# Loading and normalising the input by halves of the tokens, with the first four projection tiles formed by halves

## The edit

`X` is loaded by halves of the tokens (all features of 256 tokens in each transfer), the first one ahead of the constants. For each half VectorE adds the eight blocks pairwise down to two, TensorE forms the mean of these two, and of squares which VectorE has partly added likewise. The functions of the norm by halves, `ln2_*`, become `half_*` with a name, and serve both norms. The first four tiles of the input projection are formed over the first half of the tokens, then over the second; the second half's sum of squares stands behind the second of these half tiles. ScalarE does a square root of a constant first; the wait for the parameters moves to the shift.

```diff
             for h in range(2):
-                sp.dma_start(X[:, 4 * h:4 * h + 4], x[h * S:(h + 1) * S].rearrange("(c p) s -> p c s", p=P))\
+                sp.dma_start(X[:, :, HALF[h]], x[:, HALF[h]].rearrange("(c p) s -> p c s", p=P))\
                     .then_inc(x_loaded[h], 16)
+                if h == 0:
+                    sp.dma_start(cstt[:, :], cst).then_inc(constants_loaded, 16)
...
+            def half_mean(name, h):
+                t = A0[f"{name}_{h}"]
+                if t >= 4:
+                    a_read(pe, t - 4)
+                pe.wait_ge(half_summed, 2 * LN[name]["index"] + h + 1)
+                for n in range(2):
+                    mm = pe.matmul(abank(t)[:, 0:H], mean_d, half_sums(h)[:, n], start=(n == 0),
+                                   stop=(n == 1 and name == "ln_in"))
...
+            def half_mean_square(name, h):
+                t = A0[f"{name}_{h}"] + 1
...
+                pe.wait_ge(half_squared, 8 * LN[name]["index"] + 4 * h + 4)
+                for n in range(2):
+                    pe.matmul(abank(t)[:, 0:H], mean_d, SQ[:, 6 + n, HALF[h]], start=(n == 0), stop=False)
+                pe.wait_ge(half_squares, 2 * LN[name]["index"] + h + 1)
+                for n in range(2):
+                    mm = pe.matmul(abank(t)[:, 0:H], mean_d, SQ[:, n, HALF[h]], start=False, stop=(n == 1))
+                mm.then_inc(a_full, 1)
...
-            stats("ln_in")
-            pe.wait_ge(loaded, 32)
-
-            for n in range(19):
-                tile(T0["in"] + n, Xr, norm="ln_in" if n == 0 else None)
+            half_mean("ln_in", 0)
+            half_mean_square("ln_in", 0)
+            half_mean("ln_in", 1)
+            four_by_halves(T0["in"], "ln_in", {(0, 1): lambda: half_mean_square("ln_in", 1)})
+            for n in range(4, 19):
+                tile(T0["in"] + n, Xr)
...
-            act.wait_ge(loaded, 32)
-            norm_act("ln_in")
+            act.activation(stat[:, 52:53], cm("one", 1), ACT.Sqrt, bias=cm("zero", 1))
+            half_square("ln_in", 0)
+            half_deviation("ln_in", 0)
+            half_scale_and_shift("ln_in", 0)
+            half_square("ln_in", 1)
+            half_deviation("ln_in", 1)
+            half_scale_and_shift("ln_in", 1)
...
+            def x_sums(h):
+                dve.wait_ge(x_loaded[h], 16)
+                for j in range(1, 4):
+                    if j > 1:
+                        sync()
+                    ins = dve.tensor_tensor(half_sums(h), pairs(X, 0, h) if j == 1 else half_sums(h), pairs(X, j, h),
+                                            ALU.add)
...
+            x_sums(0)
+            half_centre("ln_in", 0)
+            half_add_squares("ln_in", 0)
+            x_sums(1)
+            half_inverse("ln_in", 0)
+            half_centre("ln_in", 1)
+            half_add_squares("ln_in", 1)
+            half_inverse("ln_in", 1)
             dve.wait_ge(constants_loaded, 16)
-            for h in range(2):
-                dve.wait_ge(x_loaded[h], 16)
-            norm_dve("ln_in")
             dve.wait_ge(loaded, 32)
```

More of the change, by code:

```diff
@@ L67 @@
           ("fatt", 0, 4 * FOX_H), ("fout", 12, 12), ("up1", 44, 0), ("down1", 33, 12)]
-AUX = [("ln_in", 2), ("qrms", 1), ("kvrms", 1), ("uv", 4), ("poolw", 4), ("att", 4 * HEADS1), ("convln", 2), ("ln1", 5),
+AUX = [("ln_in_0", 2), ("ln_in_1", 2), ("qrms", 1), ("kvrms", 1), ("uv", 4), ("poolw", 4), ("att", 4 * HEADS1), ("convln", 2), ("ln1", 5),
        ("route", 1), ("xtok1", 8), ("count", 1), ("slots", 1), ("mout0", 4), ("ln2_0", 2), ("mout1", 4), ("ln2_1", 2),
@@ L188, in build @@
         tok_sum, y_filled = sem("tok_sum"), sem("y_filled")
-        ln2_summed, ln2_centred, ln2_squared, ln2_squares, ln2_scaled, ln2_done = (
-            sem(n) for n in ("ln2_summed", "ln2_centred", "ln2_squared", "ln2_squares", "ln2_scaled", "ln2_done"))
+        half_summed, half_centred, half_squared, half_squares, half_scaled, half_done = (
+            sem(n) for n in ("half_summed", "half_centred", "half_squared", "half_squares", "half_scaled", "half_done"))
         xg_loaded, yo_sent = [sem(f"xg_loaded{n}") for n in range(2)], [sem(f"yo_sent{n}") for n in range(2)]
@@ L370, in norm @@
             total["squared"] += c
-        norm("ln_in", 8, X, X, "ln_in_g", "ln_in_b", "ln_eps")
         norm("qrms", 3, CQ, CQ, "q_norm_g", None, "rms_eps")
@@ L402, in done @@
                 return x_done, 16 * RNORM[name]["index"] + 8 * h + k + 1
-            if name == "ln2":
-                return ln2_done, 8 * h + k + 1
-            return ln_done, norm_done(name, k)
+            return half_done, 16 * LN[name]["index"] + 8 * h + k + 1
         def norm_done(name, k=None):
@@ L424, in twice, with half_sums @@
             return v.rearrange("p (o s) -> p o s", o=1).to_broadcast([P, 2, H])
-        def ln2_sums(h):
+        def half_sums(h):
             return pairs(SQ, 1, 1 - h)
+        LN = {"ln_in": dict(index=0, src=X), "ln2": dict(index=1, src=R)}
         def conv_gate_tile(m):
@@ L471, in _ @@
         def _(sp):
-            sp.dma_start(cstt[:, :], cst).then_inc(constants_loaded, 16)
             for h in range(2):
-                sp.dma_start(X[:, 4 * h:4 * h + 4], x[h * S:(h + 1) * S].rearrange("(c p) s -> p c s", p=P))\
+                sp.dma_start(X[:, :, HALF[h]], x[:, HALF[h]].rearrange("(c p) s -> p c s", p=P))\
                     .then_inc(x_loaded[h], 16)
+                if h == 0:
+                    sp.dma_start(cstt[:, :], cst).then_inc(constants_loaded, 16)
             sp.dma_start(part[:, :], par).then_inc(loaded, 16)
@@ L598, in stats @@
                     for k, v in enumerate(src):
-                        if name == "ln_in":
-                            pe.wait_ge(x_loaded[k // 4], 16)
                         mm = pe.matmul(abank(t)[:, :], ones, v, start=(k == 0), stop=(k == len(src) - 1))
@@ L618, in provisional_mean @@
                 pe.matmul(abank(t)[:, :], mean_p, R[:, 0], start=True, stop=True).then_inc(a_full, 1)
+            def half_mean(name, h):
[6 more added lines that the diff above has]
+                                   stop=(n == 1 and name == "ln_in"))
+                if name == "ln2":
+                    a_read(pe, t - 1)
+                    for n in range(2):
+                        mm = pe.matmul(abank(t)[:, 0:H], mean_d, R[:, 6 + n, HALF[h]], start=False, stop=(n == 1))
+                mm.then_inc(a_full, 1)
+            def half_mean_square(name, h):
+                t = A0[f"{name}_{h}"] + 1
+                if t >= 4:
+                    a_read(pe, t - 4)
+                pe.wait_ge(half_squared, 8 * LN[name]["index"] + 4 * h + 4)
+                for n in range(2):
+                    pe.matmul(abank(t)[:, 0:H], mean_d, SQ[:, 6 + n, HALF[h]], start=(n == 0), stop=False)
+                pe.wait_ge(half_squares, 2 * LN[name]["index"] + h + 1)
+                for n in range(2):
+                    mm = pe.matmul(abank(t)[:, 0:H], mean_d, SQ[:, n, HALF[h]], start=False, stop=(n == 1))
+                mm.then_inc(a_full, 1)
             def r_stats(name, h):
@@ L659, in four_by_halves @@
                         if h == 0:
-                            m_read(pe, t - 4)
+                            if t >= 4:
+                                m_read(pe, t - 4)
                             pe.wait_ge(slab_full[slab % NS], 16 * (slab // NS + 1))
@@ L667, in four_by_halves @@
                                            start=(k == 0), stop=(k == C8 - 1))
-                            if k == 0 and (j == 0) == (h == 0):
+                            if k == 0 and (j == 0) == (h == 0) and (h or n0):
                                 mm.then_inc(slab_used, 1)
@@ L960, in ple_half @@
                     if h and j == 1:
-                        ln2_mean_square(0)
+                        half_mean_square("ln2", 0)
             def token_transposes(h):
@@ L971, in token_transposes @@
                     tr.then_inc(a_full, 1)
[L973 to L993, removed]
             ple_half(0)
             token_transposes(0)
-            ple_half(1, lambda: ln2_mean(0))
+            ple_half(1, lambda: half_mean("ln2", 0))
             st["n"] += 3
@@ L1102, in seven_products @@
                 st["n"] += 44
-            seven_products("s_in", "ln2", {(1, 3): lambda: ln2_mean(1), (2, 3): lambda: ln2_mean_square(1)})
+            seven_products("s_in", "ln2", {(1, 3): lambda: half_mean("ln2", 1),
+                                            (2, 3): lambda: half_mean_square("ln2", 1)})
             def sout_first(n):
@@ L1330, in residual_norm, with half_square, half_deviation, half_scale_and_shift @@
                 scale_and_shift(name, 1)
+            def half_square(name, h):
+                n = LN[name]
+                for j in range(4):
+                    act.wait_ge(half_centred, 8 * n["index"] + 4 * h + j + 1)
+                    act.activation(pairs(SQ, j, h), pairs(n["src"], j, h), ACT.Square).then_inc(half_squared, 1)
```

(76 more changed lines are left out.)

## The program it belongs to

```python
def layer_norm(x, g, b):
    xf = x.astype(jnp.float32)
    mu = jnp.mean(xf, axis=-1, keepdims=True)
    xc = xf - mu
    var = jnp.mean(xc * xc, axis=-1, keepdims=True)
    return (xc * lax.rsqrt(var + LN_EPS) * g.astype(jnp.float32) + b.astype(jnp.float32)).astype(x.dtype)
...
    proj = jnp.matmul(h, w_in)      # h is layer_norm(x, ln_in_g, ln_in_b)
    u_pool, u_conv, c_q, c_kv, k_r, g_logits = jnp.split(proj, IN_SPLITS, axis=-1)
```

## The kernel as it stood

| | |
|---|---|
| median of 3 runs | 2670.97 us |
| profiled execution, its own time | 2666.91 us |
| its span | 2665.1 us |
| TensorE (PE) busy | 2589.9 us, 97% |
| VectorE (DVE) busy | 1163.9 us, 44% |
| ScalarE (ACT) busy | 554.0 us, 21% |
| mean granted clock of TensorE | 0.992 |
| PE busy from 0 to 33.47 us | 16.40 us, granted clock 0.94 |
| PE busy from 33.47 to 67 us | 33.53 us, granted clock 0.95 |
| PE busy from 67 to 165 us | 98.00 us, granted clock 1.00 |

### One profiled run, no edit

One profiled execution on the slowest core, in us unless ns is written; L12 is line 12 of the kernel. 1 busy time (PEld: TensorE's weight loads), 2 busy tenths in 40 slices (PEclk: granted clock), 3 DMA queues, 4 the chain that ended last, 5 costly groups with the idle time before them and its releaser, 6 DMA issues.

```text
span 2665.1 us, 28816 instructions
## 1 busy us (share of the span) xinstructions
PE 2589.9 (97%) x9628; PEld 1701.2 (64%) x9628; DVE 1163.9 (44%) x2133; ACT 554.0 (21%) x1194; POOL 81.9 (3%) x117
## 2 busy tenths in 40 slices
PE   7998999999999999999998999999999999999998
PEld 3445444476444447888744888866844558888667
DVE  3046664152111117647375666631330656666313
ACT  2124002021000002212232222210221533222102
POOL 0001000000000001000020000000000100000000
PEclk9999999999999999999999999999999999999999
DMA  3224221226999963222211222223322013222233
GB/s 129 71 71 158 79 75 59 79 88 251 357 334 334 335 231 120 87 91 86 73 48 59 99 87 87 87 79 111 111 88 71 24 40 103 87 87 87 79 103 127
DMA packets 89058, 317.79 MB, mean 119 GB/s; under 512 B 9552, under 2 KB 11600, under 8 KB 88944
## 3 DMA queue, kind: packets, MB, share of 16 engines
q1 hardware_dynamic: 80096, 283.33, 31.2%
q10 hardware_dynamic: 5152, 19.92, 1.9%
q0 software_dynamic: 3728, 13.44, 1.5%
HBM read 294.56 MB, written 22.02 MB: 119 GB/s over the span
## 4 chain that ended last, share of the span: by engine, by line
PE 95%; DVE 2%; issue 1%; ACT 1%; DMA 0%; ACTq 0%; DVEq 0%; SPq 0%
PE bank L575 35%; PE bank L1059 27%; PE bank L871 12%; PE bank L1038 3%; PE bank L666 2%; PE bank L1114 2%; PE bank L688 2%; PE bank L715 1%; PE bank L1123 1%; PE bank L1237 1%; PE bank L1249 1%; PE bank L611 1%; PE bank L698 1%; PE bank L883 1%; PE bank L601 1%
## 5 line engine op out<-in xcount | busy, mean ns | idle before, releaser
L575 PE MATMUL bank<-arena,ring 128*128 128x256 f32 (+2 forms) x1824 | 557.2, 465 | 2.6 <-DVEq L2119 1.6
L575 PEld LDWEIGHTS bank<-arena,ring 128*128 128x128 f32 x1824 | 346.4, 190 | 208.7 <-issue 177.4
L575 PE MATMUL bank<-X,ring 128*128 128x512 f32 x912 | 398.0, 594 | 6.7 <-ACT X L1296 5.8
L871 PE MATMUL bank<-arena 128*128 128x512 f32 x768 | 332.7, 592 | 3.0 <-ACT arena L1512 1.9
L1059 PE MATMUL bank<-SQ,arena 128*128 128x256 f32 x1440 | 330.4, 379 | 0.0
L575 PEld LDWEIGHTS bank<-X,ring 128*128 128x128 f32 x912 | 173.6, 191 | 225.8 <-issue 224.8
L1059 PEld LDWEIGHTS bank<-SQ,arena 128*128 128x128 f32 x1440 | 273.6, 190 | 37.2
L871 PEld LDWEIGHTS bank<-arena 128*128 128x128 f32 x768 | 144.5, 190 | 178.5 <-issue 178.5
L1059 PE MATMUL bank<-X,ring 128*128 128x256 f32 x960 | 227.4, 379 | 0.0
L1059 PEld LDWEIGHTS bank<-X,ring 128*128 128x128 f32 x960 | 182.3, 190 | 25.6 <-issue 0.9
L1059 PE MATMUL bank<-SQ,ring 128*128 128x256 f32 x480 | 113.5, 379 | 0.9 <-DVE R L2433 0.9
(11 more groups left out here) (345 smaller groups left out, 2534.1 us busy)
## 6 DMA issues: line engine op xcount, KB each, us to landing
ring<-w_stream SPq DMA_DIRECT2D x336, 512.0 KB, 3.3
arena<-w_stream SPq DMA_DIRECT2D x192, 512.0 KB, 5.7
y_slots<-X ACTq DMA_DIRECT2D x1, 9216.0 KB, 26.0
y_slots<-arena ACTq DMA_DIRECT2D x16, 512.0 KB, 7.2
X<-x_t SPq DMA_DIRECT2D x2, 1024.0 KB, 8.1
x_tok<-arena ACTq DMA_DIRECT2D x1, 2048.0 KB, 6.9
out_t<-X SPq DMA_DIRECT2D x16, 128.0 KB, 2.3
part<-params SPq DMA_DIRECT2D x1, 824.0 KB, 10.7
```

The costliest lines, as they stand in the source:

```text
L575: mm = pe.matmul(mbank(t)[:, 0:width], w, r, start=(k == 0), stop=(k == len(rhs) - 1))
L871: mm = pe.matmul(bank[t % 4][:, :], w_, ERING[:, at:at + S], start=(k == 0), stop=(k == len(lhs) - 1))
```

## Forecast, written ahead of the run

TensorE, 97% busy, was taken to bound the span, waiting long early only before 33.47 us. A start 12.5 us earlier, less 0.5 and 1.8 given back, nets about 10 us: 2661 us, range 2657 to 2667.

## Timing with the edit

The edit hardly moved the run time (-0.48%).

| | before | after |
|---|---|---|
| median of 6 runs each | 2671.33 us (2670.46 to 2676.53) | 2660.38 us (2655.42 to 2663.16) |
| ratio, with its 95% interval | | 0.9952 (0.9937 to 0.9967) |
| profiled execution, its own time | 2666.91 us | 2655.42 us |
| its span | 2665.1 us | 2653.6 us |
| PE busy, share of the span | 2589.9 us, 97% | 2580.8 us, 97% |

The change made the kernel faster by 10.95 us in the median, 0.41%. The ratio in the table is taken over all runs and is not the quotient of the medians; it puts the gain at 0.48% (0.33 to 0.63). Most of what follows is therefore read at fixed places inside the traces.

The account below looks back on a forecast made before the run.

Parts of the forecast that it names:

- halves of the links: Chain before the input projection: each link cut to half, so the projection starts near 21 us, 12.5 earlier.
- What is given back: First four tiles: 128 half passes, 28.0 us against 27.5, and eight passes of the second half's squares, 1.8 us.
- The slow first passes recur once: Start of the projection: slow passes (24 took 12.1 us, about 1.8 over 24 x 0.43) come once again.
- The second half is ready in time: Behind the first tiles: second half normalised by about 36 us, before TensorE asks for it near 38.7.
- The strongest way to come out otherwise: Loading X: one-kilobyte rows halve the rate, TensorE stalls between halves, low clock lasts longer: 2676 us; slower 0.04.
- an earlier start reaches the end almost whole: From 33.47 us the projection runs without a gap, so an earlier start there should carry to the end.

## Afterwards

### Why the prediction was right

It forecast 2661 us, faster by about 10 us; measured were 2660.38 us and 10.95 us less than before.

**The main cause.** The layer norm at the start used to end before TensorE could start the input projection. Split by tokens, the chain to the first projection pass handles 256 tokens at a time, and the second half's norm runs on VectorE and ScalarE while TensorE already forms tiles from the first half. The first pass came at 21.52 us where it had come at 33.47, and a fixed place in unchanged code near 150 us came 9.91 us earlier. With everything of the change kept but the first four tiles formed at full width, the first pass came at 34.66 us, that place 1.97 us later than before the change, and the kernel took 2670.30 us (0.9994 of before, 0.9984 to 1.0003): the gain was gone. With two other parts alone at full width, the first transfer of X ahead of the constants and VectorE adding blocks by pairs, the first pass came at 35.07 us and the kernel took 2670.96 us (0.9995, 0.9985 to 1.0004). Inside the split these parts do count: the place near 150 us came 3.50 us later with the loads of before, and 1.95 us later with the first half's sum formed by TensorE.

**The chain to the first pass.** Forecast was a start near 21 us, from halves of the links: first half of X landed near 5.5 to 6 us, its sum 8.1, mean 10.2, squares 13.6, their sum 17.2. Measured were 6.28, 8.46, 10.66, 13.83 and 17.67, and the start at 21.52. Each point of the chain came 0.2 to 0.8 us later than forecast, beginning with the landing. Further links of the chain before the change:

```profile
17.73 0.70 DVE X L1775
...
18.52 1.28 ACT L1284
...
20.50 7.15 PE bank L611 x16
...
27.67 0.70 ACT STD L1290
```

The 11.95 us divide, by the two chains, into 2.0 for the landing (8.32 to 6.30), 5.0 from there to the first centring (9.41 to 4.38), 2.9 from there to the end of the squares' sum (9.94 to 7.01) and 2.0 for square root, reciprocal, scale and shift (5.80 to 3.83).

One part of these 2.9 us is named in no term of the forecast: before, a table load of 1.28 us stood on the chain in front of ScalarE's first square, and a second one, hidden behind the squares' sum, in front of the square root. Timeline before:

```profile
18.52 1.28 ACT L1284 ACT_TABLE_LOAD   x1 [18.52 <-DVE X L1775]
...
24.10 1.28 ACT L1290 ACT_TABLE_LOAD   x1
```

And after:

```profile
0.74 1.28 ACT L1422 ACT_TABLE_LOAD   x1 [0.74 <-PEq L2984]
```

Now the square root of a constant has its table loaded at 0.74 us, and no load stands at either place. The Trainium skill, ScalarE activation tables: per-element evaluation and per-set limits, section What a function is on this engine, says that functions of one set need no switch and that two sets are one load of 1283 ns apart; the trace agrees, with 1283 ns for each load. No run timed this part alone; with the early loads and the pair adds at full width, but without the early square root, a load stood in front of the first square again (18.08 us).

**What is given back.** Forecast were 0.5 us for 128 half passes in place of 64 whole ones, and 1.8 us for the second half's squares among them, 2.3 in all. Measured: 0.216 us a half pass at full clock (0.219 forecast), so that 128 of them cost 0.1 us more than 64 whole ones at 0.43; 1.72 us for the squares; and in all 11.95 - 9.91 = 2.04 us.

**The slow first passes recur once.** So it was: a granted clock of 0.56 from 21.52 to 25.40 us, about 1.9 us lost, against 0.56 from 33.47 to 37.00 us before, about 1.8 us lost. But it isn't a fixed cost. With the loads of before put back, and with the first half's sum formed by TensorE, the first pass came at 26.36 and at 24.80 us, the clock was 1.00 from there on, and the first 32 passes took 7.50 us instead of 8.83. That the cost stayed the same is in part luck.

**The second half is ready in time.** Forecast was a second half normalised by about 36 us against a need near 38.7. Its first block was ready at 35.8 us and needed at 39.0, but the whole half was normalised only at 39.2, some 3 us later than forecast and just after TensorE came to it. This cost nothing, since TensorE takes block after block: it did not wait between the halves.

**The strongest way to come out otherwise** was that rows of one kilobyte halve the load rate and VectorE reaches the second half late. They did not: the first megabyte landed at 6.28 us, 5.54 us after its issue, and in the first 17 us the transfers moved 333 GB/s where they moved 329 before. The Trainium skill, DMA: Bandwidth & Descriptors, section Specifications, puts the least size for line rate at 512 B; rows of 1 KB are above it, and the trace agrees, with these 333 GB/s. The new order of loading even proved a part of the gain: with constants first and X by feature halves the first add began at 11.14 us instead of 6.30, and the kernel took 2667.20 us (0.9981).

**The end.** That an earlier start reaches the end almost whole held: 9.91 us near 150 us, 11.49 us in the last 50 us of the span. The median gained 10.95 us, 1 us more than forecast and than the place near 150 us shows. Such differences come and go in unchanged stages, where the two executions differ in granted clock too (0.97 and 0.99 from 165 to 330 us); which part of them belongs to the change, if any, stays open.

### What to carry to other kernels

When one engine bounds a kernel, look for the stretches where it waits in a serial chain of the other engines, at the start above all, and cut that chain along an axis on which the consumer can begin with a part: the second part's chain then costs the bounding engine no wait as long as each of its blocks is ready when the consumer comes to it (the first at 35.8 against 39.0 us here). Making the sums cheaper and loading earlier without the cut brought nothing in the one kernel that tried it, but inside the cut each microsecond taken from the first part's chain, by loading that part first or by adding ahead of TensorE, moved the bounding engine's start by as much (4.84 and 3.28 us here, of which 3.50 and 1.95 were left behind the first tiles). Count what the smaller pieces give back (2.04 of 11.95 us here) before calling it worth it.

### What the hardware showed that was not expected

The granted clock at the start of the projection differed between nearly equal kernels. In the kernel after TensorE had been waiting 2.51 us for ScalarE; the clock was still 1.00 at its first pass (21.52 us), fell before 22 us and stood at 0.50 until past 25 us. With the loads of before put back, and with the first half's sum formed by TensorE, it had been waiting 2.16 us, and the clock stayed at 1.00. Before the change, after a wait of 5.83 us, it was 0.50 at the first pass and 0.56 in the mean from 33.47 to 37.00 us, and with the first four tiles at full width it stood at 0.50 until 39.30 us. The delay of 4.84 us that the loads of before put ahead of the first pass therefore cost 3.50 us at the place near 150 us, and the 3.28 us of TensorE's sum cost 1.95. What sets the clock one way or the other in kernels so alike stays open. An experiment that shifts such a start should be read behind the first tiles, not at the first pass.
